# Second tile's output-projection pieces moved to gathers 22 to 25, and ten gather buffers from gather 32

## What was changed

The pieces of wB0 to wB3 go behind gathers 22, 23, 24 and 25, both pieces of a job behind one gather (before: one piece behind each of the gathers 22 to 29). Their banks are 6, 5, 3 and 7 (before 6, 5, 6, 7). VectorE adds them to the rows at gathers 28, 29, 29 and 31 (before 25, 27, 29, 31), counted by a semaphore of their own. The ten buffers are used from gather 32 on (before 34), in an order in which the four new ones come first.

```diff
-EARLY, WIDER = 16, 34
+EARLY, WIDER = 16, 32
...
-    return (8, 9, 0, 1, 2, 3)[(q - EARLY) % 6] if q < WIDER else (4, 5, 6, 7, 8, 9, 0, 1, 2, 3)[(q - WIDER) % NB]
+    return (8, 9, 0, 1, 2, 3)[(q - EARLY) % 6] if q < WIDER else (4, 5, 6, 7, 2, 3, 8, 9, 0, 1)[(q - WIDER) % NB]
...
-for _i, _b in enumerate((6, 5, 6, 7)):
-    WORK += [(f"wB{_i}", "v", 23 + 2 * _i, (25, 27, 29, 31)[_i], _b)]
+SECOND_PIECES = ((22, 22), (23, 23), (24, 24), (25, 25))
+for _i, (_b, _drain) in enumerate(zip((6, 5, 3, 7), (28, 29, 29, 31))):
+    WORK += [(f"wB{_i}", "b", SECOND_PIECES[_i][1], _drain, _b)]
...
-WORK_DRAINS = {e: [w[0] for w in WORK if w[1] == e] for e in "va"}
-WORK_ORDINAL = {n: i + 1 for e in "va" for i, n in enumerate(WORK_DRAINS[e])}
+WORK_DRAINS = {e: [w[0] for w in WORK if w[1] == e] for e in "vab"}
+WORK_ORDINAL = {n: i + 1 for e in "vab" for i, n in enumerate(WORK_DRAINS[e])}
...
+    if job[:2] == "wB":
+        return SECOND_PIECES[int(job[2])]
...
-        work_drained = {"v": sem("work_drained_v"), "a": sem("work_drained_a")}
+        work_drained = {"v": sem("work_drained_v"), "a": sem("work_drained_a"),
+                        "b": sem("second_tile_drained")}
...
                     if job not in ("la1", "lb1"):
                         drain_work(job, q)
+                for job in work_until("b", q):
+                    drain_work(job, q)
```

## The computation

```python
xp = xp + merge_branches(ga, gbr, ya, yb, w_branch_a, w_branch_b, w_out)   # ... = m @ w_out
h  = rms_norm(xp, g_norm_ffn)
q  = (h @ w_q).reshape(T, 8, 2, 64)
s  = einsum('thcd,hcnd->thcn', q, sub_keys)
sv, si = top_k(s, 16)                      # per half key
fv, fpos = top_k(sv[..., 0, :, None] + sv[..., 1, None, :], 16)
act = gelu(einsum('thkd,td->thk', u[eidx], h))
xp = xp + einsum('thk,thkd->td', softmax(fv) * act, v[eidx])
```

## Where the time went without the edit

| | |
|---|---|
| time, three executions | 974.17, 974.69, 978.77 us (median 974.69) |
| profiled execution: its own time, its span | 976.88 us, 974.2 us |
| busy: TensorE, VectorE, ScalarE, GpSimd | 76%, 61%, 39%, 31% |
| indirect gathers | 288, 306.16 MB, 75.5% of the DMA engines' time |
| GB/s in slices 12 to 16 of 40 (24.4 us each, 268 to 390 us) | 423, 354, 284, 424, 427 |
| chain of waits: DMA, TensorE, VectorE | 46%, 32%, 9% of the span |

### Its profile

One profiled execution on the slowest core, in us unless ns is written; L12 is line 12 of the kernel. 1 busy time (PEld: TensorE's weight loads), 2 busy tenths in 40 slices (PEclk: granted clock), 3 DMA queues, 4 the chain that ended last, 5 costly groups with the idle time before them and its releaser, 6 DMA issues.

```text
span 974.2 us, 13809 instructions
## 1 busy us (share of the span) xinstructions
PE 738.4 (76%) x4618; PEld 381.0 (39%) x4618; DVE 591.3 (61%) x1472; ACT 384.4 (39%) x1175; POOL 298.8 (31%) x317
## 2 busy tenths in 40 slices
PE   6999989989897967764856765866865856766664
PEld 4777767577564523311411311412411411211121
DVE  2121453564547788588577767777766766754454
ACT  2141533232235454546644334335334334333344
POOL 3100010203232533343343434333433343333330
PEclk9999999999998976866685755755755855555555
DMA  9932229638999799999999999999999999999993
GB/s 335 305 104 87 87 87 286 253 137 318 394 423 354 284 424 427 425 427 427 424 427 425 428 425 428 425 427 423 428 425 427 426 428 427 425 428 427 426 426 160
DMA packets 67675, 347.44 MB, mean 357 GB/s; under 512 B 8931, under 2 KB 14150, under 8 KB 30726
## 3 DMA queue, kind: packets, MB, share of 16 engines
q0 software_dynamic: 42352, 306.16, 75.5%
q1 hardware_dynamic: 25120, 40.34, 12.3%
q10 hardware_dynamic: 134, 0.08, 0.0%
HBM read 344.03 MB, written 3.54 MB: 357 GB/s over the span
## 4 chain that ended last, share of the span: by engine, by line
DMA 46%; PE 32%; DVE 9%; issue 7%; ACT 6%; ACTq 0%; DVEq 0%; POOL 0%; POOLq 0%
DMA uv<-in_peer_uv,idx 45%; PE ps L676 10%; PE ps L1101 5%; PE ps L1113 2%; DVE uv L2003 2%; PE ps L1025 2%; PE ps L1078 2%; PE ps L668 1%; PE ps L767 1%; ACT acts L1419 1%; ACT wz L1422 1%; ACT h L1457 1%; ACT acts L1411 1%; PE ps L786 1%; ACT L1411 1%
## 5 line engine op out<-in xcount | busy, mean ns | idle before, releaser
L2003 DVE CUSTOM_DVE_ANT_0 uv<-ps,uv 128x1024 f32<-128x1024 f32 x288 | 350.1, 1222 | 197.5 <-DMA uv<-in_peer_uv,idx 172.6
L637 POOL DMA_INDIRECT uv<-in_peer_uv,idx x288 | 276.2, 959 | 468.8 <-PE ps L1101 403.9
L1101 PE MATMUL ps<-uv,wz 128*32 128x256 f32 x2304 | 265.3, 547 | 200.5 <-ACT wz L1422 199.7
L1411 ACT ACTIVATE acts<-dots 128x1 f32<-128x1 f32 x288 | 58.2, 202 | 378.2 <-DVE dots L2003 377.9
L1101 PEld LDWEIGHTS ps<-uv,wz 128*32 128x32 f32 x2304 | 53.8, 129 | 381.1 <-ACT wz L1422 357.9
L676 PE MATMUL ps<-hT,ring 128*128 128x256 f32 (+2 forms) x512 | 123.0, 399 | 0.0
L676 PEld LDWEIGHTS ps<-hT,ring 128*128 128x128 f32 x512 | 96.1, 190 | 22.6 <-issue 1.0
L1422 ACT ACTIVATE wz<-cst,acts 128x32 f32<-128x32 f32 x288 | 92.5, 321 | 9.4
L1419 ACT ACTIVATE acts<-acts,wT 128x1 f32<-128x1 f32 x288 | 84.8, 295 | 9.3
L1078 PE MATMUL ps<-hla,e 128*128 128x512 f32 x160 | 78.2, 580 | 11.0 <-DVE dots L2003 11.0
L1078 PE MATMUL ps<-hlb,e 128*128 128x512 f32 x128 | 74.4, 680 | 0.0
(11 more groups left out here) (340 smaller groups left out, 741.6 us busy)
## 6 DMA issues: line engine op xcount, KB each, us to landing
ring<-in_w_in SPq DMA_DIRECT2D x8, 2048.0 KB, 8.2
uv<-in_peer_uv,idx POOLq DMA_INDIRECT x288, 20.2
ring<-in_w_out SPq DMA_DIRECT2D x2, 2048.0 KB, 8.1
tslot<-in_w_out SPq DMA_DIRECT2D x2, 2048.0 KB, 19.5
tslot<-in_w_branch_a SPq DMA_DIRECT2D x2, 1024.0 KB, 10.6
tslot<-in_w_branch_b SPq DMA_DIRECT2D x1, 2048.0 KB, 17.5
tslot<-in_w_peer_q SPq DMA_DIRECT2D x1, 2048.0 KB, 8.2
ring<-in_w_peer_q SPq DMA_DIRECT2D x1, 2048.0 KB, 10.2
```

The lines of the kernel that those rows point to most:

```text
L637: pool.indirect_dma_start(uv[s][:, :], None, peer_uv, bass.IndirectOffsetOnAxis(ap=idx[:, u, at:at + 1], axis=0)).then_inc(uv_landed[s], 16)
L1101: ins = pe.matmul(ps[32 * c:32 * c + 32, bank, c0:c0 + 256], wz[q % NS], uv[s][:, D + 256 * c:D + 256 * c + 256], start=opens, stop=True, ...
L1411: act.activation(acts[:, 0, s:s + 1], dots[:, s:s + 1], ACT.Gelu).then_inc(gelu_done, 1)
L2003: dve.tensor_tensor_reduce(u, rows, u, 1.0, 0.0, ALU.mult, ALU.add, dots[:, s:s + 1]).then_inc(dotted, 1)
```

## On the chip

About level: a run takes 0.28% less time than it did.

The changed kernel took 973.69 us (median of 20 executions, 969.98 to 976.64), the kernel before 976.24 us (20 executions in the same comparison, 973.35 to 979.04). The ratio is 0.9972 with a 95% interval of 0.9963 to 0.9981: 2.6 us faster (1.9 to 3.6 by the interval), where 3.9 were forecast. The forecast time was 970.8 us; it took the 3.9 us off 974.69, the median of three executions, which over 20 executions is 976.24. The profiled execution took 976.18 us with a span of 974.2 us. It is one of the slowest of its 20 and no faster than the profiled one of before (976.88 and 974.2 us), so the trace has to be read for where the time came from and where it went again.

The account below looks back on a forecast made before the run. The unbroken DMA stream to the end bounds the kernel; last piece at 317.5 plus 0.8 issues gather 32 at 318.3, gather 34's turn comes at 323.3 instead of 327.2, gaining 3.9 from 974.69: 970.8 us, range 968.5 to 975.0.

Parts of the forecast that it names:

- What bounds the kernel: Behind gather 34: DMA engines busy to the kernel's end, so a microsecond is saved only if that unbroken stream starts earlier.
- When the last piece is done and gather 32 goes: TensorE from 298.8: moved pieces and work between end at about 317.5, gather 32's issue follows 0.8 later, at 318.3 us.
- the four pairs: TensorE from 298.8: four pairs of moved pieces, each 3.85 us (1.99 a piece, slightly overlapped), 15.4 us together.
- the half list: Last item in TensorE's order from 298.8 to about 317.5, reckoned at 0.7 to 1.0 us.
- The size of the step at gather 34: Start of the unbroken stream: gather 34 takes its turn at 323.3 us instead of 327.2, gain 3.9 us.
- VectorE's work behind it: Dot products 26 and 27 some 2 us later, level by dot 32; DMA waits ahead of 35 and 36 (2 us) go.
- The step that failed: Gather 67, issued at 404.69, needed at about 409: with work there 2 us earlier, the 3.9 us just fit.
- The strongest way to slower: Lower TensorE clock under moved pieces: last piece near 321, kernel about 977 us; slower by over 0.5% had chance 0.11.

## Afterwards

### Why the prediction was right in direction and 1.3 us too large

The kernel was forecast at 970.8 us and took 973.69. Of the 2.9 us between them 1.6 are in the base: 974.69 us was the median of three executions of the kernel before, and 20 give 976.24. The other 1.3 are the gain, 3.9 us forecast and 2.6 measured; the interval of the ratio, 1.9 to 3.6 us, leaves 3.9 out.

The main cause of the 2.6 us gained is that the last output-projection piece of the second tile is ready earlier, so that the unbroken stream of gathers, which bounds the kernel to its end, starts 3.6 us sooner. With the moved pieces alone the kernel took 973.07 us against 975.92 (ratio 0.9982, 0.9969 to 0.9994); with the wider buffers alone it took 981.22 (ratio 1.0051, 1.0032 to 1.0070), because gather 32 then waits for that piece and GpSimd stands idle for 12.26 us.

- What bounds the kernel. The forecast said that behind gather 34 the DMA engines are busy to the end, and that only an earlier start of the stream counts. Right: from 341 to 390 us and from 438 to 950 us both kernels move 423 to 428 GB/s, and in five of six other kernels the last gather moved with the start of the stream, within 0.8 us.
- When the last piece is done and gather 32 goes. Forecast 318.3 us, measured 318.6 after setting the traces level at gather 22. That the two agree so closely is luck: the four pairs had been put at 3.85 us each and took 3.7, the half list at 0.7 to 1.0 and took 0.6, but the first pair took 5.41 at the lower clock level, 1.7 us that the sum did not hold. In a trace in which all four pairs ran at the higher level gather 32 went at 316.9, 1.4 us ahead of the forecast. Gather 32 was 1.4 us later than before (forecast 1.1), and 33 and 34 followed without a hole.
- The size of the step at gather 34. Forecast 3.9 us, measured 3.6.
- VectorE's work behind it. The forecast said that dot products 26 and 27 come 2 us later, that VectorE is level at dot product 32 and 2 us earlier behind dot products 35 and 36, as their waits for the DMA (1.17 and 0.80 us) fall away. Dot products 26 and 27 came 2.5 us later, and 32 was level (329.91, aligned 328.7, against 328.94). But at 35 and 36 a wait for TensorE took the place of the wait for the DMA (0.36 and 1.17 us; TensorE's granted clock was 0.50 from 325 to 335 us), and dot product 37 came 0.8 us earlier, not 2. By dot product 50 the 2 us were there (aligned 374.6, against 376.7).
- The step that failed: that with the work there 2 us earlier the whole gain would just fit at gather 67. The forecast saw the tight place and judged it passable, with no term for the lower clock level there. Gather 67 had 6.5 us to spare in the kernel before (12.0 us from issue to landing, against 5.5 into an empty queue). The stream now wants it about 4 us sooner, which left some 2.5, and then the work between dot products 50 and 57 took 24.9 us instead of 21.2 in the profiled execution, so that dot product 57 came 1.6 us later than before and gather 67 2.1 us later (aligned): TensorE's granted clock was 0.50 from 380 to 390 us and again from 400 to 415, the first pieces of unit 3's queries took 3.68 us instead of 2.05, and everything behind them in the chain (the queries' copy, the second tile's normalization, dot product 57) slid. The DMA engines were short of gathers from 405 to 420 us and lost 3.2 us of transfer; by bytes moved the changed kernel was 3.3 us ahead at 405 us and level at 420. The slow stretch alone is not enough: with the moved pieces alone it took 24.2 us and there was no hole, for dot product 50 came at 372.6 us (aligned), 1.9 us sooner than in the changed kernel, and gather 67 kept 3.4 us to spare (8.9 us from issue to landing).
- The strongest way to slower. The forecast named the lower clock level under the moved pieces, which would put the last piece near 321 us and the kernel at about 977. The lower level met one pair of four and cost 1.7 us; the last piece still ended at 317.8 us (aligned), and in the kernel with the lighter queries, which has the same pieces, all four pairs ran at the higher level. It did not make the kernel slower.

How sure is the place of the loss? The trace shows it for the profiled execution, which is one of the slowest of its 20 and itself began 1.25 us late ahead of the moved work. With the queries of unit 3 cut to an eighth, which is TensorE work ahead of that place, the hole was gone and the kernel took 971.39 us against 975.92 (ratio 0.9966); with these queries done twice the hole stayed and the kernel took 974.86 against 976.13 (0.9989, 0.9968 to 1.0010), while the kernel before took either change without a measurable difference (1.0002 and 0.9995). Each of these agrees with the late stretch as the place of the loss, but the intervals of the changed kernel's three versions touch one another. That the late stretch can eat the gain is shown; how much of the 1.3 us missing in the median it ate is argued, not measured. Part of the spread also comes from the start of the stream, where the clock under the first pair of pieces moved gather 32 between 316.9 and 318.6 us aligned: in the four traces with the moved pieces the stream started 3.6, 3.0, 5.3 and 5.3 us sooner than before. Where it starts 5.3 us sooner, more than 1.3 us can be lost later and the median still come out as it did.

### What to carry to other kernels

When a stage bound by transfers is made to start earlier, every compute stage behind it gives up that much of its slack: read the slack of each from the time between issue and landing, less that time with an empty queue, and take the smallest, at the lower clock level too. Here a buffer that becomes free with the last piece was worth nothing until the piece was early: the moved work alone was 2.9 us faster by the medians, the wider set alone 5.3 us slower.

### What the runs showed of the hardware

- The clock level of TensorE under the same instructions differs between traces. The same pair of pieces took 5.41 us in one and 3.72 in another; the same eight matmuls of queries 3.68 and 2.05. In both kernels the clock rose within stretches in which the engine was busy for 5.00 of 5 us: the kernel before from 385 to 390 us (granted clock 0.92 there), the changed one from 390 to 395 (0.70). The section "What's actually happening" of the Trainium skill's page "TensorE: Matmul & The Clock Gate" says that the throttled state is the default and that activity lifts it; the trace agrees, but busy time alone did not tell when. These are the stretch from 381 to 393 us in the changed kernel, 11.70 us busy at a granted clock of 0.50, and the same stretch in the kernel before, 10.80 us busy at 0.80:

```profile
381.00:393.00 12.00, 11.70 (x54) 7.25 (x55) 6.19 (x16) 4.09 (x15) 2.98 (x4) 0.50 1.01 427
381.00:393.00 12.00, 10.80 (x78) 6.62 (x79) 8.31 (x18) 4.09 (x15) 4.50 (x5) 0.80 1.01 425
```

- With the same instructions and data, 20 executions spread over 6.7 us (969.98 to 976.64), more than twice the effect of the change, 2.6 us. One profile of each kernel would have said "no difference": both spans are 974.2 us.
